# A decoder layer on eight cores: when the weights of the mixer are fetched, in which order ScalarE serves attention, when the last statistics are taken, and how the input is loaded

## The edit

Five things. (1) GpSimd issues the mixer's weights for chunk c + 1 after pair (c, 0), once the shifted copies of chunk c - 1 have landed, and not the weights of chunk c + 2 right after pair (c, 2); units of the output projection move likewise. (2) In an attention step ScalarE copies pT and aT first and then takes the exponentials. (3) In the last block the statistics of a tile are taken between the additions of the next tile. (4) The input lies in DRAM by three token groups of four parts each, and goes in between six weight units, two of which lie in space that the down weights use later. (5) TensorE's first units follow that order: three pairs j = 0, 1, 2 rather than two.

```diff
 FFN1 = Feed(1, [(0, 384), (384, 384), (768, 384)], list(range(9)), list(range(1, 9)) + [0],
-            [(0, 0), (0, 1), (0, 2), (1, 0), (1, 1), (1, 2)])
+            [(0, 0), (1, 0), (0, 1), (1, 1), (2, 0), (2, 1), (0, 2), (1, 2), (2, 2)])
...
-        slot_of = {u: i % 4 for i, u in enumerate(units)}
+        slot_of = {u: i if i < 6 else (i - 6) % 4 for i, u in enumerate(units)}
...
+            def as_it_lands(g, b0, units):
+                for b in range(len(units)):
+                    take(b0 + b)
+                for part in range(4):
+                    PE.wait_ge(xT_in[4 * g + part], 0)
+                    for b, (kind, j) in enumerate(units):
+                        w = weights((kind, 1, j))
+                        for k in range(4 * part, 4 * part + 4):
+                            i = e.matmul(bank[b0 + b][:, 0:384], w[:, k, :], xg[:, g, k, :], start=(k == 0), stop=(k == KC - 1))
+                        if part == 3:
+                            key = (kind, 1, j, g)
+                            give(b0 + b, i, key, (silu, key) if kind == "gate" else (prod, (1, j, g)))
+                            last_use[(kind, 1, j)] = key
+
             def first1():
...
+                as_it_lands(0, 0, [("gate", 0)])
+                ring["n"] = 1
+                ffn_group(FFN1, "up", 0, 0)
+                ffn_group(FFN1, "gate", 1, 0)
+                ffn_group(FFN1, "up", 1, 0)
+                as_it_lands(1, 4, [("gate", 0), ("up", 0), ("gate", 1), ("up", 1)])
+                ring["n"] = 0
+                ffn_group(FFN1, "gate", 2, 0)
+                ffn_group(FFN1, "gate", 2, 1)
+                ffn_group(FFN1, "up", 2, 0)
+                ffn_group(FFN1, "up", 2, 1)
+                as_it_lands(2, 4, [("gate", 0), ("up", 0)])
+                ring["n"] = 6
+                for j in (1, 2):
+                    ffn_group(FFN1, "gate", j, 2)
+                    ffn_group(FFN1, "up", j, 2)
...
             def attn_iter(it):
-                if 0 <= it + 2 < NB:
-                    softmax(it + 2)
                 if 0 <= it + 1 < NB:
                     t = it + 1
                     ACT.wait_ge(mm, ("pT", t))
...
+                if 0 <= it + 2 < NB:
+                    softmax(it + 2)
...
                     add_down(FFN2, 3, q, t)
                     if t > 1 and q == 0:
+                        tile_sums(3, t - 1, (down, (2, 3, 3, t - 1)))
+                    if t > 1 and q == 1:
+                        tile_rstd(3, t - 1)
                         last_mean(t - 1, D)
-                    if t > 1 and q == 1:
+                    if t > 1 and q == 2:
                         last_root(t - 1, D)
-                tile_stats(3, t, (down, (2, 3, 3, t)))
+            tile_stats(3, 8, (down, (2, 3, 3, 8)))
...
+            def load_input(g):
+                for part in range(4):
+                    xT_in[4 * g + part].by(e.dma_start(out=xg[:, g, 4 * part:4 * part + 4, :],
+                                                       in_=xT_d[g, part].rearrange("p (k t) -> p k t", k=4)), 0)
+
             load(("gate", 1, 0))
...
+            load_input(0)
+            for u in (("up", 1, 0), ("gate", 1, 1), ("up", 1, 1)):
+                load(u)
+            load_input(1)
+            load(("gate", 1, 2)); load(("up", 1, 2))
+            load_input(2)
+            ffn(FFN1, 3)
...
-                    if g == 2 and c <= 5:
-                        load(("cg", c + 2)); load(("ca", c + 2))
-                    if (c, g) == (4, 0):
+                    if g == 0 and 1 <= c <= 6:
+                        POOL.wait_ge(h4_in[(c - 1) % 2], (c - 1, 1))
+                        load(("cg", c + 1)); load(("ca", c + 1))
+                    if (c, g) == (3, 1):
                         POOL.wait_ge(res_v, (1, 4, 1))
                         load_out(0); load_out(1)
-                    if (c, g) == (7, 1):
-                        POOL.wait_ge(mm, ("o", NB - 1))
+                    if (c, g) == (7, 0):
+                        POOL.wait_ge(ex, ("p", NB - 1))
+                        POOL.wait_ge(h4_in[0], (6, 0))
                         load_out(2); load_out(3)
+            POOL.wait_ge(mm, ("o", NB - 1))
+            POOL.wait_ge(h4_in[0], (6, 1))
+            load_out(4)
             conv_square(6, 1)
             POOL.wait_ge(h4_in[1], (7, 1))
-            load_out(4); load_out(5)
+            load_out(5)
```

More of the change, by code:

```diff
@@ L78, in __init__ @@
         self.f, self.groups, self.tiles, self.last_tiles = f, groups, tiles, last_tiles
-        self.order = first_units + [(j, g) for j in range(2, NFC) for g in range(len(groups))]
+        self.first = 1 + max(j for j, g in first_units)
+        self.order = first_units + [(j, g) for j in range(self.first, NFC) for g in range(len(groups))]
     def block_of(self, j):
@@ L135, in one_pass @@
     dt_in = lambda name, shape: nc.dram_tensor(name, shape, F32, kind="ExternalInput").ap()
-    xT_d = dt_in("xT", [KC, 128, T])
+    xT_d = dt_in("xT", [3, 4, 128, 4 * 384])
     xr_d = dt_in("xr", [T, D])
@@ L163, in one_pass @@
         setup = sig("setup")
-        xT_in = [sig(f"xT_in{k}", 16) for k in range(KC)]
+        xT_in = [sig(f"xT_in{k}", 16) for k in range(12)]
         r_in = [sig(f"r_in{i}", 16) for i in range(9)]
         row_in = [sig(f"row_in{i}", 16) for i in range(3)]
-        w_in = [sig(f"w_in{s}", 16) for s in range(4)]
+        w_in = [sig(f"w_in{s}", 16) for s in range(6)]
         o_in = [sig(f"o_in{s}", 16) for s in range(14)]
@@ L229, in one_pass @@
         xb = sb("xb", [128, KC, T], BF16, at["Y"])
+        xg = sb("xg", [128, 3, KC, 384], BF16, at["Y"])
+        wx = sb("wx", [128, 2, KC, 128], BF16, at["Y"] + 36864 + 2 * 12288)
         M = sb("M", [128, KC, TOWN], BF16, at["M"])
@@ L288, in one_pass @@
         dl = {1: dl1, 2: dl2}
-        xsrc = {1: xb, 2: M}
         at_bank = {}
@@ L328, in weights, with ffn_input @@
                 PE.wait_ge(w_in[slot_of[unit]], unit)
-                return wring[:, slot_of[unit]]
+                return wring[:, slot_of[unit]] if slot_of[unit] < 4 else wx[:, slot_of[unit] - 4]
+            def ffn_input(F, g, k):
+                return xg[:, g, k, :] if F.f == 1 else M[:, k, g * 512:(g + 1) * 512]
             def ffn_group(F, kind, j, g):
@@ L335, in ffn_group @@
                 for k in range(KC):
-                    i = e.matmul(bank[b][:, 0:n], w[:, k, :], xsrc[F.f][:, k, t0:t0 + n], start=(k == 0), stop=(k == KC - 1))
+                    i = e.matmul(bank[b][:, 0:n], w[:, k, :], ffn_input(F, g, k), start=(k == 0), stop=(k == KC - 1))
                 key = (kind, F.f, j, g)
@@ L370, in ffn @@
                         f_first()
-                        todo = [x for x in todo if x[0] >= 2]
+                        todo = [x for x in todo if x[0] >= F.first]
                     for (j, g) in todo:
@@ L386, in ffn @@
                                     turn(1, F.last_tiles[n - 1])
-            def first1():
[L390 to L406, removed]
+            def as_it_lands(g, b0, units):
[11 more added lines that the diff above has]
+                            last_use[(kind, 1, j)] = key
@@ L810, in tile_stats, with tile_sums @@
             def tile_stats(f, t, after):
+                tile_sums(f, t, after)
+                tile_rstd(f, t)
+            def tile_sums(f, t, after):
                 DVE.wait_ge(*after)
@@ L819, in tile_stats, with tile_rstd @@
                 small.by(e.tensor_tensor(st[:, t, 10:11], st[:, t, 10:11], st[:, t, 9:10], ALU.add), (f, t, "var"))
+            def tile_rstd(f, t):
                 DVE.wait_ge(root, (f, t))
@@ L1109, in load @@
                 i = units.index(u)
-                s = i % 4
-                if i >= 4:
-                    pu = units[i - 4]
+                s = slot_of[u]
+                if i >= 6:
+                    pu = units[i - 4 if i >= 10 else i - 6]
                     if pu[0] == "out":
@@ L1121, in load @@
                        "v": lambda: win_d[9], "ca": lambda: win_d[10 + u[1]], "cg": lambda: win_d[18 + u[1]]}[u[0]]()
-                w_in[s].by(e.dma_start(out=wring[:, s], in_=src.rearrange("p (k f) -> p k f", k=KC)), u)
+                w_in[s].by(e.dma_start(out=wring[:, s] if s < 4 else wx[:, s - 4], in_=src.rearrange("p (k f) -> p k f", k=KC)), u)
             def load_out(n):
@@ L1133, in load_down @@
                     POOL.wait_ge(mm, ("down", F.f, 2, 3, F.tiles[-1]))
+                elif F.f == 1 and L == 2:
+                    POOL.wait_ge(mm, last_use[("up", 1, 2)])
                 elif L >= 3:
@@ L1225, in sp_program @@
             for i in range(9):
-                SP.wait_ge(mm, ("up", 1, 2 + i, 0))
+                SP.wait_ge(mm, ("up", 1, 3 + i, 0))
                 r_in[i].by(e.dma_start(out=r[:, i, :], in_=xr_d[i * 128:(i + 1) * 128, :]), "x")
@@ L1379, in make_in_maps @@
         m["xr"] = xi
-        m["xT"] = np.ascontiguousarray(xi.T.reshape(KC, 128, T))
```

(1 more changed line is left out.)

## The computation

```python
def reference(x, ...):                      # x: (4, 2048, 2048) float32, D_FF 5632
    x = layer_norm(ALPHA * x + 0.5 * swiglu_ffn(x, w1_gate, w1_up, w1_down), ln1_g, ln1_b)
    u = x @ w_in + b_in                     # 2048 -> 1024 q, 128 k, 128 v, 1024 a, 1024 gate
    q, k, v, conv_in = split(u)
    attn = sliding_window_attention_with_sinks(q, k, v, sinks)   # 16 heads of 64, 2 kv heads, window 128
    a, gate = split(conv_in)
    h = causal_depthwise_conv31(a * sigmoid(gate)) + dw_b
    conv = silu(layer_norm(h, conv_ln_g, conv_ln_b))
    mixed = concatenate([attn, conv]) @ w_out + b_out
    x = layer_norm(ALPHA * x + mixed, ln2_g, ln2_b)
    return layer_norm(ALPHA * x + 0.5 * swiglu_ffn(x, w2_gate, w2_up, w2_down), ln3_g, ln3_b)

def swiglu_ffn(x, w_gate, w_up, w_down):
    return (silu(x @ w_gate) * (x @ w_up)) @ w_down
```

## The kernel as it stood

| | before |
|---|---|
| time, median of three runs | 2472.81 us |
| profiled execution, its time and its span | 2471.95 us, 2470.9 us |
| TensorE busy | 2346.4 us (95%) |
| TensorE busy in 0 to 52 us; core's DMA rate there | 28.05 us; 140 GB/s |
| TensorE busy in 52 to 1150 us | 1086.30 us of 1098 |
| TensorE busy in 1150 to 1300, granted clock | 118.99 us of 150, 0.93 |
| TensorE busy in 1300 to 1450, granted clock | 121.20 us of 150, 0.90 |
| TensorE busy in 1680 to 2400 us | 716.47 us of 720 |
| input parts, at first | 16 of 288 KB (bf16), beside 4 weight units of 512 KB |
| last 100 matmuls of the down projection | start 2424.65 us, last 22.18 us |
| first addition of tile 7 and of tile 8 on VectorE | start 2442.03 us and 2452.29 us |

### One profiled run, no edit

The page is one execution under the profiler, slowest core; times in us unless marked ns, Lnnn a source line. Parts: engine busy times, 40 slices in busy tenths (PEclk is TensorE's granted clock), DMA queues, the critical chain, the costliest instruction groups (busy, mean ns, idle before and its releaser), DMA issues.

```text
span 2470.9 us, 33277 instructions; the slowest of 8 cores (2464.2 to 2470.9 us)
## 1 busy us (share of the span) xinstructions
PE 2346.4 (95%) x13113; PEld 1207.2 (49%) x13256; DVE 711.1 (29%) x1358; ACT 417.1 (17%) x1033; POOL 181.4 (7%) x311
## 2 busy tenths in 40 slices
PE   6999999999999999989787799999999999999996
PEld 3665466545654565444444345444444444444442
DVE  0111211121112111677664347342200221121137
ACT  0000000000000001536454327000000000000022
POOL 2000000000000000000021210100000001000000
PEclk9999999999999999999998899999999999999998
DMA  9984047414742276053344390764066317524622
GB/s 141 181 161 82 13 75 115 69 24 67 114 69 34 44 109 105 1 145 64 63 89 92 78 199 7 145 114 101 10 112 112 58 18 130 94 41 68 116 62 113
DMA packets 51129, 212.15 MB, mean 86 GB/s; under 512 B 5792, under 2 KB 8864, under 8 KB 42912
## 3 DMA queue, kind: packets, MB, share of 16 engines
q0 software_dynamic: 38448, 165.30, 41.3%
q1 hardware_dynamic: 12528, 44.70, 5.7%
HBM read 360.51 MB, written 14.75 MB: 152 GB/s over the span
## 4 chain that ended last, share of the span: by engine, by line
PE 82%; DMA 6%; DVE 4%; ACT 4%; issue 3%; POOL 1%; SPq 0%; DVEq 0%; ACTq 0%; POOLq 0%
PE ps L336 51%; PE ps L352 21%; PE ps L548 4%; DMA scr<-hch 3%; DMA H<-scr 2%; PE ps L419 1%; DMA xb<-xT 1%; ACT junk L628 1%; PE ps L505 1%; PE ps L514 1%; ACT xb L637 1%; ACT e L679 1%; DVE r L1085 1%; DVE stt L918 1%; DVE r L807 1%
## 5 line engine op out<-in xcount | busy, mean ns | idle before, releaser
L336 PE MATMUL ps<-xb,wring 128*128 128x384 bf16 x4096 | 666.3, 326 | 0.9 <-ACT sil L619 0.9
L336 PE MATMUL ps<-M,wring 128*128 128x512 bf16 x2759 | 605.6, 379 | 3.0
L336 PEld LDWEIGHTS ps<-xb,wring 128*128 128x128 bf16 x4096 | 400.7, 98 | 266.2 <-issue 1.2
L352 PE MATMUL ps<-dring,hT 128*128 128x512 bf16 x2265 | 497.0, 379 | 2.5
L790 DVE TENSOR_TENSOR hT<-sil,ps 128x384 bf16<-128x384 f32 (+1 forms) x220 | 133.6, 608 | 1135.4 <-PE ps L336 1096.9
L336 PEld LDWEIGHTS ps<-M,wring 128*128 128x128 bf16 x2816 | 275.4, 98 | 331.8
L619 ACT ACTIVATE sil<-ps 128x384 f32<-128x384 f32 (+1 forms) x220 | 117.1, 533 | 1642.6 <-PE ps L336 1642.5
L352 PEld LDWEIGHTS ps<-dring,hT 128*128 128x128 bf16 x2312 | 226.2, 98 | 272.5
L807 DVE SCALAR_TENSOR_TENSOR r<-ps,r 128x512 f32<-128x512 f32 x272 | 186.1, 690 | 371.7 <-PE ps L352 370.5
L352 PE MATMUL ps<-dlast,hT 128*128 128x512 bf16 x664 | 146.6, 379 | 0.8
L514 PE MATMUL ps<-xb,wring 128*128 128x352 bf16 x768 | 122.7, 319 | 0.0
(11 more groups left out here) (123 smaller groups left out, 1058.8 us busy)
## 6 DMA issues: line engine op xcount, KB each, us to landing
wring<-w1g POOLq DMA_DIRECT2D x44, 512.0 KB, 6.4
wring<-w1u POOLq DMA_DIRECT2D x44, 512.0 KB, 7.6
wring<-w2g POOLq DMA_DIRECT2D x44, 512.0 KB, 6.6
wring<-w2u POOLq DMA_DIRECT2D x44, 512.0 KB, 6.8
wring<-win POOLq DMA_DIRECT2D x26, 512.0 KB, 7.2
dring<-w1d POOLq DMA_DIRECT2D x8, 1408.0 KB, 17.1
dring<-w2d POOLq DMA_DIRECT2D x8, 1408.0 KB, 16.0
r<-xr SPq DMA_DIRECT2D x9, 1024.0 KB, 10.3
```

The lines of the kernel that those rows point to most:

```text
L336: i = e.matmul(bank[b][:, 0:n], w[:, k, :], xsrc[F.f][:, k, t0:t0 + n], start=(k == 0), stop=(k == KC - 1))
L352: i = e.matmul(bank[b][:, :], hT[F.f][:, c, col:col + 128], w[:, c, :], start=(c == 0), stop=(c == nb - 1))
```

## On the chip

Run time went down by 2.4%.

The changed kernel takes 2413.64 us, against 2472.74 us for the kernel before in the same comparison: a ratio of 0.9764 with a 95% interval of 0.9742 to 0.9786. The profiled spans are 2412.3 and 2470.9 us, 58.6 us apart.

The account below looks back on a forecast made before the run. TensorE, busy for 95% of the span, was taken to bound the kernel. Gains of 28 (held weights), 8 (clock), 6 (copies first), 5 (start) and 9 (end) sum to 56 us, giving 2417 us, range 2402 to 2438.

Parts of the forecast that it names:

- Held weights: Mixer: holding the weights until the shifted copies have landed takes 28 of the 35.1 us TensorE waits before those copies.
- the prediction's own 5 to 7 us a chain: Mixer: holding the weights until the copies have landed shortens each of six chains by 5 to 7 us.
- The clock: Mixer: tap matmuls run slower after waits because the granted clock has dropped; fewer gaps give 8 us back.
- Copies ahead of the exponentials: Mixer's attention steps: helps only where exponentials wait for VectorE, as a transpose needs both; 6 us.
- The start: TensorE's 18.3 us wait for input: work starts after a sixth of it but needs six units; about 5 us gained.
- The end: VectorE's last addition starts 11.8 us behind TensorE's end; spreading the waits on ScalarE's square and root gains 9 us.
- The way to the other side: Mixer: GpSimd stands at copies before scaling the next gate, attention slips; half the gain, 2440 us; chance within 2%: 0.36.

## Afterwards

### Why the prediction was right, and where its split was not

**The time.** 2417 us was predicted, in 2402 to 2438; 2413.6 us was measured. The main cause is in the mixer, 47 of the 58.6 us by the two profiles. There TensorE no longer stands for the shifted copies of the convolution's input (35.1 us of waits became 5.8), the steps of attention go round faster, and the matmuls between the gaps run at a higher granted clock.

**Held weights: right.** The prediction took 28 us from the waits for the copies; 29.3 us went. With weights issued beside it, the write of a chunk to DRAM takes 10.2 us; after the change it takes 3.0. With this part alone undone the write took 9.2 us, the waits were 38.3 us and the kernel 2444.4 us, 31 us more. The guess that a whole chunk alone would take about 6 us was twice too long. It did not fit the prediction's own 5 to 7 us a chain either, as 10.2 less 6 is 4.2; the write is 7.2 us shorter. The six waits ahead of whole chunks, 27.6 us, are all gone. Five were at most 5.1 us. The sixth was 10.8 us, more than the shorter write covers. There the reads, too, had run beside two units of the output projection and took some 10 us instead of 5, which the prediction did not look at. The wait that is left, 5.8 us, is for part of the last chunk. The Trainium skill ("DMA: Bandwidth & Descriptors", section on queues, rings and completion order) says that a DMA engine takes its queues in turn, a packet from each; a write on SyncE's queue that takes three times as long while GpSimd's queue is full agrees with that.

**The clock: right in kind, shared between two parts.** 8 us were predicted, from fewer waits for the shifted copies. From the first (gate, a) pair to the second channel sums the matmuls are 10.9 us shorter in all, with a granted clock of 0.96 against 0.90. With the weights put back beside the copies, TensorE's busy time there is 7.4 us longer than in the changed kernel; with ScalarE's old order put back it is 4.9 us longer. The slow matmuls stand behind the gaps: after a wait of 5.8 us the 32 matmuls of the convolution's taps still take 3.60 us, with no wait 1.91. In the kernel before, the granted clock of the two such groups that the prediction compared was 0.50 (1.2 GHz) and 1.00 (2.4 GHz).

**Copies ahead of the exponentials: the step that was mis-sized.** The prediction gave them 6 us, on the ground that a transpose needs the copy and the exponentials alike. In the two traces the waits before the transposes and the scores of attention do fall by 8.0 us, but that is not what the order is worth. With the order alone undone the kernel took 2436.5 us, 23 us more. In many of the attention steps that go with a (gate, a) pair, the pace is set by a loop that TensorE is not in: exponentials and whatever stands behind them on ScalarE, the next gate's tanh, GpSimd's scaling, VectorE's gate product, in the first eight steps 2.34 us of residual work, the maxima, and again the exponentials. The old order had 1.18 us of copies in it, and a step took 9.21 us instead of 8.04. Useless work of 0.66 us, put where the copies had been, made it 8.69 us and the kernel 8.5 us longer, though nobody waited for that work. Of the 23 intervals between gates, 13 were longer by 1.12 to 1.18 us with the old order, 15.2 us together. The rest of the 23 us was not divided further. The Trainium skill ("Perfetto Trace Analysis", section on optimization strategy) advises to look at the gaps of the engine that matters and at what releases them. Here the row of such gaps in the kernel before (15.9 us in 15 waits for the copy) named only the last link, and the chain followed for a whole step showed the loop.

**Why the sum came out all the same.** The two mixer changes are worth more together than apart. Each wait hid part of the other: with the weights alone held, 32.7 us of waits for the shifted copies went but 7.1 us came back before the transposes and scores, and the kernel took 2447.9 us. From the first (gate, a) pair to the second channel sums, 43.7 us are gained. The weights bring 25.5 of them alone, the order 11.2 alone, and 7.0 come only with both. The prediction had put 28 us and the clock's 8 us on the weights, more than they bring alone, and 6 us on the order, less than it brings. The two errors nearly cancel, 42 us for the mixer against 47 measured, and that is luck.

**The start: 3.5 us where 5 were predicted.** The prediction let work start after a sixth of the input. A part is in fact a twelfth of it (384 KB of 4.6 MB), and the first matmul did not come sooner: 12.54 us against 11.99. What improved is the time behind it. TensorE has done the first 128 matmuls at 43.61 us instead of 49.67, 6 us sooner. But 2.23 us are given back at 87.60 us, where a gate unit that was issued at 62.51 us has not landed: a 1.5 MB quarter of the down weights was issued at 60.43 us on the same queue. The chain of waits of the changed kernel there (start us, us, what):

```profile
62.51 24.84 DMA wring<-w1g
...
87.60 2.44 PE ps L342 x14
```

Over the 24 cores of three profiles with the old start and 40 of five with the new one, the v projection starts at 1084.9 and 1081.4 us on average.

**The end: right.** 9 us were predicted for the last statistics, 8.9 measured from TensorE's last matmul to the end of the span. With the mixer's two changes and the old statistics, VectorE's last addition again started 11.8 us behind TensorE's end; with the statistics spread over the next tile's additions, 3.2 us behind. This part was not run alone.

**The way to the other side did not come.** The prediction feared 2440 us if GpSimd, standing at the shifted copies, scaled the gates too late. GpSimd did stand there before the mixer's weights, 12.4 us in four waits, and nothing behind it was late enough to matter: with that wait taken out the kernel took 2411.3 us, within its interval the same.

### What to carry to other kernels

When engines pass work in a ring, follow the chain for one whole period and list what stands in it only because an engine works in order. Where the ring sets the pace, such work costs its full length each time round, whoever waits for it. A bulk load that is not needed yet can be issued a little later than a short transfer that is, and placing it in the program may do this without a wait. Two waits in the same pipeline should be valued together: removing one lets the other show.

### What the runs showed of the hardware

A write of 265 KB to DRAM on SyncE's queue took 2.7 to 3.0 us (medians of the runs) with the weights held and 9.2 to 10.2 us with two 512 KB units issued beside it on GpSimd's queue. The reads of 263 KB that followed took 4.8 to 5.2 us at the median. The four that met two other 512 KB units took 9.7 us at the median and 10.5 us at most. A 512 KB unit issued 2.1 us behind a 1.5 MB load on the same queue took 24.8 us to land, against a median of 5.5 us for its kind.
